# Hybrid gMLP and S5 block: 1024-token supertiles, S5 packed as 8 steps x 16 channels through DRAM, other table setup

## What was changed

- `ST` goes from 512 to 1024 (16 supertiles to 8): each weight block is used for two halves of 512 tokens in turn. 36 blocks of 128 x 2048 in place of 40 of two sizes, a ring of 8 in place of 10; the host lays the float32 weights out as these blocks (`wf`), and the channels of x_b are permuted in the weights.
- S5 input: ScalarE (before: VectorE) copies x_b out of PSUM; it is written to DRAM (`ubd`) and read back as `U8`, whose rows are 8 steps x 16 channels of one group. A group's states then take one matmul of K = 128 for each of re and im (64 output rows, 128 columns). Eight units of four groups go one by one between the V and U tiles, with their own two PSUM banks.
- S5 output: one 128x128 matmul a group (`Kc`), plus K = 64 ones for the states; after its GELU, y goes through DRAM (`gyd`) to be on channel rows again. It moves from behind GB to between the GA/AD tiles.
- GA tiles alternate with AD tiles, GB tiles with BD tiles; the sigmoid gates keep 4 small buffers in place of the whole `tga`.
- x, xT, rs and all S5 transfers are issued from SyncE's queue together with the weights (before: x, xT and rs from ScalarE's and GpSimd's).
- The tables are made by fewer and longer VectorE operations; `Kc` is written from a small table through DRAM by 32 DMAs. x and xT of the first supertile are loaded during the setup.

```diff
-ST = 512
+ST = 1024
-NR = 10
+NR = 8
-    WS = sbuf("WS", [128, 4, 8, 2, 128], BF16)
-    VV = sbuf("VV", [128, 16, 8, 2, 32], BF16)
-    Kc = sbuf("Kc", [128, 4, 8, 128], BF16)
+    WS = sbuf("WS", [128, 16, 2, 128], BF16)
+    VV = sbuf("VV", [128, 16, 2, 128], BF16)
+    Kc = sbuf("Kc", [128, 32, 128], BF16)
...
+        def ub_read(st, T):
+            e.wait_ge(q_ubw[T], 16 * (st + 1))
+            for j in range(8):
+                e.dma_start(out=U8[16 * j:16 * j + 16, T, :, :], in_=ubd[T, :, j, :].rearrange("(h g) c -> h g c", g=8)).then_inc(q_ubr[T], 16)
+        def gy_read(st, T):
+            e.wait_ge(q_gyw[T], 16 * (st + 1))
+            for j in range(8):
+                e.dma_start(out=gy[:, T, 128 * j:128 * j + 128], in_=gyd[T, 16 * j:16 * j + 16, :, :].rearrange("h g c -> (h g) c")).then_inc(q_gyr[T], 16)
...
+        e.wait_ge(d_tab, marks["R"])
+        e.dma_start(out=krd.rearrange("T p w -> p T w"), in_=...).then_inc(q_krw, 16)
+        for gp in range(3, 6):
+            load_w(gp)
+        e.wait_ge(q_krw, 16)
+        for i in range(8):
+            for T in range(4):
+                e.dma_start(out=Kc[16 * i:16 * i + 16, 8 * T:8 * T + 8, :],
+                            in_=krd[T].rearrange("(g h) w -> h g w", g=8)[:, :, 112 - 16 * i:240 - 16 * i]).then_inc(q_krr, 16)
+        e.wait_ge(o_rs, 1)
+        e.dma_start(out=rsd[0].rearrange("c p -> p c"), in_=rs8[:], allow_slow_non_contiguous=True).then_inc(q_rsd, 16)
+        e.wait_ge(q_rsd, 16)
+        e.dma_start(out=rs_bc[:], in_=rsd[0]...to_broadcast([128, ST])).then_inc(q_bc, 16)
...
-        def ws_pair(st, G0):
-            for G in (G0, G0 + 1):
-                for ri in range(2):
-                    for j in range(8):
-                        for s in range(4):
-                            i = e.matmul(bank(s)[:, c0:c0 + 64], lhsT=WS[32 * s:32 * s + 32, G, j, ri, :],
-                                         rhs=ub[32 * s:32 * s + 32, G, 64 * j:64 * j + 64], ...)
+        def s5_in(st, u):
+            e.wait_ge(q_ubr[u // 2], 128 * (st + 1))
+            if u < 2:
+                e.wait_ge(a_ub, 8 * st + 7 + u)
+            else:
+                e.wait_ge(d_rot, 16 * st + 2 * (u - 2) + 2)
+            for a in range(2):
+                q = 2 * u + a
+                for ri in range(2):
+                    for m in range(2):
+                        i = e.matmul(bank(bk)[64 * m:64 * m + 64, o:o + 128], lhsT=WS[:, q, ri, 64 * m:64 * m + 64],
+                                     rhs=U8[:, q // 4, 2 * (q % 4) + m, :], ...)
+        def s5_out(st, T):
+            for g in range(8):
+                e.matmul(bank(4 + g % 2)[...], lhsT=Kc[:, 8 * T + g, :], rhs=U8[:, T, g, :], ...)
+            e.wait_ge(o_hs, 16 * st + 4 * T + 4)
+            for a in range(4):
+                for ri in range(2):
+                    for m in range(2):
+                        i = e.matmul(bank(4 + m)[...], lhsT=VV[64 * m:64 * m + 64, q, ri, :], rhs=hsh[64 * m:64 * m + 64, q, ri, :], ...)
...
+            for C in range(8):
+                wide(gp("V", 0), C, xnT, pr, p_v)
+                if C in (1, 3):
+                    s5_in(st, C // 2)
+            for i in range(16):
+                tile(gp("U", ct // 2), 128 * (ct % 2), 256, 8, xh(h), (4, 5, 2, 3, 0, 1)[i % 6], p_u)
+                if i in (0, 3, 6, 9, 12, 15):
+                    s5_in(st, 2 + i // 3)
...
+            gate_a(0)
+            for i in range(16):
+                if i < 15:
+                    gate_a(i + 1)
+                tile(gp("AD", ct // 2), ..., (6, 7, 2, 3)[i % 4], p_ad, ...)
+                if i in (1, 4, 7, 10):
+                    s5_out(st, i // 3)
...
-        for n in range(9):
...
-            tt(g3(U1), g3(P_("CR")), pr, ALU.mult)
-            tt(g3(U2), g3(P_("CI")), pi, ALU.mult)
-            tt(VR, U1, U2, ALU.subtract)
...
-        for j in range(8):
...
-            tt(g3(U1), g3(BB), pr, ALU.mult)
-            tt(g3(U2), g3(NB), pi, ALU.mult)
-            tt(WR, U1, U2, ALU.add)
...
+        tt(q4(X1), chb(BB[0], 8), pwb(0, 0, 8), ALU.mult)
+        tt(q4(X2), chb(BB[1], 8), pwb(1, 0, 8), ALU.mult)
+        tt(WFr, q4(X1), q4(X2), ALU.subtract)
...
-        while n < 64:
+        while n < 128:
...
-            e.dma_start(out=wsc[blk, :, 0:w].rearrange("p (k c) -> p k c", k=nk), in_=src).then_inc(q_cast[blk], 16)
+        for b in range(NBLK):
+            e.dma_start(out=wsc[b], in_=wf_d[b]).then_inc(q_cast[b], 16)
```

More of the change, by code:

```diff
@@ L103, in build_program @@
[L103 to L106, removed]
+    th = sbuf("th", [128, 4, 512], BF16)
+    tq = sbuf("tq", [128, 2, 512], BF16)
+    s5 = sbuf("s5", [128, 7, 512], F32)
+    ring = [sbuf("ring%d" % i, [128, 2048], BF16) for i in range(NR)]
@@ L150, in sync, with load_x @@
[L150 to L159, removed]
+        def load_x(st, C, n):
+            e.dma_start(out=xin[C % 4][:], in_=x_d[st * ST + 128 * C:st * ST + 128 * C + 128, :]).then_inc(q_xin[C % 4], 16)
@@ new lines, in load_xT, with load_w, ub_write @@
+        def load_xT(st, k):
+            e.dma_start(out=xq[k % 4], in_=xT_d[st, :, k, :]).then_inc(q_xq[k % 4], 16)
+        def load_w(gp):
+            if gp >= nst * NBLK:
+                return
+            if gp < NBLK:
+                e.wait_ge(q_cast[gp], 16)
+            e.dma_start(out=ring[gp % NR][:], in_=wsc[gp % NBLK]).then_inc(q_ring[gp % NR], 16)
+        def ub_write(st, T):
+            e.wait_ge(a_ub, 8 * st + 2 * T + 2)
+            e.dma_start(out=ubd[T], in_=ub[:, T, :].rearrange("p (j c) -> p j c", j=8)).then_inc(q_ubw[T], 16)
@@ new lines, in sync, with next_w @@
+        for k in range(4, 8):
+            e.wait_ge(d_xn, k - 3)
+            load_xT(0, k)
+        for gp in range(6, NR):
+            load_w(gp)
+        for st in range(nst):
+            nxt = st + 1 < nst
+            def next_w(i):
+                if st * NBLK + i + NR < nst * NBLK:
+                    s, v = blk_free(st, i)
+                    e.wait_ge(s, v)
+                    load_w(st * NBLK + i + NR)
+            ub_write(st, 0)
+            next_w(0)
+            ub_write(st, 1)
+            ub_read(st, 0)
+            ub_write(st, 2)
+            ub_read(st, 1)
+            next_w(1)
+            ub_write(st, 3)
+            ub_read(st, 2)
+            ub_read(st, 3)
+            if nxt:
+                for C in range(4):
+                    if st > 0:
+                        e.wait_ge(o_os, 8 * st - 3 + C)
+                    load_x(st + 1, C, 0)
+            for i in range(2, 8):
+                next_w(i)
+            if nxt:
+                for C in (4, 5):
+                    e.wait_ge(a_sq, 8 * (st + 1) + C - 3)
+                    load_x(st + 1, C, 0)
+            next_w(8)
+            if nxt:
+                for C in (6, 7):
+                    e.wait_ge(a_sq, 8 * (st + 1) + C - 3)
+                    load_x(st + 1, C, 0)
+            for i in range(9, 16):
+                next_w(i)
+            gy_write(st, 0)
+            next_w(16)
+            next_w(17)
+            gy_read(st, 0)
+            gy_write(st, 1)
+            next_w(18)
+            gy_read(st, 1)
+            next_w(19)
+            gy_write(st, 2)
+            for C in range(4):
+                e.wait_ge(a_sq, 8 * (st + 2 if nxt else st + 1) - 3 + C)
+                load_x(st, C, 0)
+            gy_read(st, 2)
+            gy_write(st, 3)
+            next_w(20)
+            gy_read(st, 3)
+            next_w(21)
+            if nxt:
+                e.wait_ge(o_rs, st + 2)
+                e.dma_start(out=rsd[(st + 1) % 2].rearrange("c p -> p c"), in_=rs8[:], allow_slow_non_contiguous=True).then_inc(q_rsd, 16)
+            next_w(22)
+            next_w(23)
+            if nxt:
+                e.wait_ge(q_rsd, 16 * (st + 2))
+                e.wait_ge(d_xn, 8 * (st + 1))
+                e.dma_start(out=rs_bc[:], in_=rsd[(st + 1) % 2].rearrange("c p -> (c p)").unsqueeze(0).to_broadcast([128, ST])).then_inc(q_bc, 16)
+                for k in (0, 1):
+                    e.wait_ge(q_gyw[2 * k], 16 * (st + 1))
+                    e.wait_ge(q_gyw[2 * k + 1], 16 * (st + 1))
+                    load_xT(st + 1, k)
+            next_w(24)
+            next_w(25)
+            if nxt:
+                for k in (2, 3):
+                    e.wait_ge(p_gp, 8 * (st + 1))
+                    load_xT(st + 1, k)
+            for i in range(26, 32):
+                next_w(i)
+            for C in range(4):
+                if nxt:
+                    e.wait_ge(d_xn, 8 * (st + 1) + C + 1)
+                    load_xT(st + 1, 4 + C)
+                if C > 0:
+                    e.wait_ge(o_os, 8 * st + C)
+                    load_x(st, 3 + C, 0)
+            e.wait_ge(o_os, 8 * st + 4)
+            load_x(st, 7, 0)
+            for i in range(32, 36):
+                next_w(i)
@@ L182, in tensor @@
[L182 to L191 removed]
```

(157 more changed lines are left out.)

1051 lines of the change are left out of this document (462 added, 589 removed).

## The computation

```python
xn = rmsnorm(x, norm_gain)
u_a, v_a, z_a, x_b, z_b, g_a, g_b = split(xn @ w_in)      # 1024, 1024, 1024, 512, 512, 1024, 1024
# mixer A
v = layernorm(gelu(v_a), ln_g, ln_b)
mixed = einsum('hts,bcshd->bcthd', tril(w_s), v) + b_s     # inside chunks of 128 positions
y_a = (gelu(u_a) * mixed * silu(z_a)) @ w_a_down
# mixer B: h_t = Abar h_{t-1} + Bbar x_b[t];  y_t = Re(C h_t) + D x_b[t], for each group
y_b = gelu(s5_scan(x_b))
p, q = split(y_b @ w_glu)
y_b = (p * sigmoid(q) * silu(z_b)) @ w_b_down
# merge
h = x + (sigmoid(g_a) * y_a + sigmoid(g_b) * y_b) @ w_out
return rmsnorm(h, final_gain)
```

## Baseline

| | before |
|---|---|
| median of 3 runs | 2713.76 us |
| profiled execution: time / span of its slowest core | 2737.45 / 2735.9 us |
| PE busy (matmul) | 2306.9 us, 84% |
| DVE / ACT / POOL busy | 1259.4 / 812.7 / 803.5 us |
| DMA | 465.62 MB, mean 170 GB/s |
| granted TensorE clock, mean by core | 0.915 to 0.937 |

### One profiled run, no edit

The page is one execution under the profiler, slowest core; times in us unless marked ns, Lnnn a source line. Parts: engine busy times, 40 slices in busy tenths (PEclk is TensorE's granted clock), DMA queues, the critical chain, the costliest instruction groups (busy, mean ns, idle before and its releaser), DMA issues.

```text
span 2735.9 us, 52676 instructions; the slowest of 8 cores (2690.1 to 2735.9 us)
## 1 busy us (share of the span) xinstructions
PE 2306.9 (84%) x18640; PEld 1114.7 (41%) x18640; DVE 1259.4 (46%) x2344; ACT 812.7 (30%) x1209; POOL 803.5 (29%) x1056
## 2 busy tenths in 40 slices
PE   0322998989898998989988998988899898989896
PEld 0321444444444444444443443444344443444343
DVE  5661635353535435353625445352543544353452
ACT  0011424242333324232423333242323423232322
POOL 2200424051423324150513324050423315041332
PEclk7556999999999999999999998999999998999998
DMA  9992766767586857676675657566575667656543
GB/s 158 128 112 78 153 198 187 195 187 184 180 172 204 171 187 155 184 210 183 180 154 193 165 194 157 187 163 170 191 176 184 159 188 184 173 183 172 191 122 96
DMA packets 171341, 465.62 MB, mean 170 GB/s; under 512 B 22992, under 2 KB 51792, under 8 KB 170960
## 3 DMA queue, kind: packets, MB, share of 16 engines
q1 hardware_dynamic: 92880, 304.89, 41.5%
q10 hardware_dynamic: 28928, 104.87, 13.7%
q0 software_dynamic: 49280, 52.50, 10.8%
HBM read 447.45 MB, written 52.46 MB: 183 GB/s over the span
## 4 chain that ended last, share of the span: by engine, by line
PE 51%; DMA 20%; DVE 11%; issue 9%; POOL 6%; ACT 2%; DVEq 1%; ACTq 0%; POOLq 0%; SPq 0%
PE psA L197 40%; DMA xin<-x 11%; DMA y<-scr 6%; POOL scr L822 4%; PE psA L299 3%; DVE junk L760 3%; DVE scr L507 2%; PE psA L324 2%; PE psA L328 2%; DVE xnT L661 2%; PE psA L305 2%; DVE xin L507 1%; DVE xin L771 1%; DMA scr<-xT 1%; DVE bn L715 1%
## 5 line engine op out<-in xcount | busy, mean ns | idle before, releaser
L197 PE MATMUL psA<-xnT,ring 128*128 128x512 bf16 x5120 | 1201.2, 392 | 142.8 <-DVE xnT L661 60.0
L197 PEld LDWEIGHTS psA<-xnT,ring 128*128 128x128 bf16 x5120 | 505.2, 100 | 755.5 <-issue 221.7
L875 POOL TENSOR_TENSOR szb<-junk,szb 128x512 bf16<-128x512 bf16 x64 | 73.6, 1150 | 833.4 <-DVE junk L751 833.4
L210 PE MATMUL psA<-ring,vn 128*128 128x512 bf16 x1024 | 228.8, 379 | 15.3 <-DVE vn L763 15.3
L210 PE MATMUL psA<-ring,xnT 128*128 128x512 bf16 x1024 | 223.6, 379 | 0.0
L197 PE MATMUL psA<-gusz,ring 128*128 128x512 bf16 x1024 | 223.6, 379 | 0.0
L751 DVE SCALAR_TENSOR_TENSOR junk<-th,psA 128x512 bf16<-128x512 bf16 x64 | 44.0, 688 | 379.2 <-PE psA L328 378.1
L737 DVE SCALAR_TENSOR_TENSOR vn<-tga,psA 128x512 bf16<-128x512 bf16 x128 | 87.9, 688 | 257.4 <-PE psA L197 257.4
L699 DVE TENSOR_TENSOR_SCAN gt<-RHO,carry,scr 128x64 f32<-128x64 f32 x512 | 169.2, 401 | 47.5 <-POOL s5u L854 39.4
L715 DVE BATCH_NORM_STATS2 bn<-psA 128x6 f32<-128x512 f32 x128 | 82.9, 690 | 222.0 <-ACT psA L406 222.0
L822 POOL TENSOR_TENSOR scr<-xin,fg_bc 128x1024 f32<-128x1024 f32 x64 | 150.5, 2351 | 80.7 <-DMA y<-scr 77.8
(11 more groups left out here) (125 smaller groups left out, 2610.5 us busy)
## 6 DMA issues: line engine op xcount, KB each, us to landing
ring<-wsc SPq DMA_DIRECT2D x512, 512.0 KB, 6.8
xin<-x ACTq DMA_DIRECT2D x128, 512.0 KB
ring<-wsc SPq DMA_DIRECT2D x128, 256.0 KB, 9.3
y<-scr POOLq DMA_DIRECT2D x64, 512.0 KB, 8.7
scr<-xT ACTq DMA_DIRECT2D x48, 512.0 KB, 7.6
wsc<-w_in POOLq DMA_DIRECT2D x24, 512.0 KB, 77.8
xq<-xT ACTq DMA_DIRECT2D x16, 512.0 KB, 13.1
rs_bc<-rsd ACTq DMA_DIRECT2D x16, 256.0 KB, 6.7
```

The costliest lines, as they stand in the source:

```text
L197: i = e.matmul(bank(bk), lhsT=ring[slot][:, 256 * k + o:256 * k + o + 128], rhs=rhs(k), start=(k == 0), stop=(k == nk - 1))
L210: i = e.matmul(bank(pb + hf), lhsT=src[:, k, 128 * C:128 * C + 128], rhs=ring[slot][:, o:o + 512], start=(k == 0), stop=(k == 7))
```

## Timing with the edit

Faster: a run takes 7.0% less time than it did.

The changed kernel takes 2534.05 us (median of 4 executions, 2517.76 to 2628.39) against 2719.59 us: ratio 0.9301, 95% interval 0.92 to 0.9401. The profiled execution took 2517.76 us. Executions in which the cores of one half of the chip show a lower clock than the others are left out of every ratio; here that is 2628.39 us, and the median of the other three is 2522.42 us.

What follows compares the result with a forecast made beforehand. TensorE was taken to bound the kernel after the setup. Setup 158 + PE work 2174 + idle and tail 105 = 2437 us, less 22 us against the median: 2415 us, 8 in 10 between 2330 and 2530.

Steps and rivals of the forecast that it cites:

- a setup of 158 us: Start of the kernel: the first projection was to come at about 158 us, 100 us earlier than before.
- a main part of 2279 us: From the first projection to the end: 2174 us of PE work plus 105 us idle, with the tail.
- S5 matmuls, before: Main part of the old kernel: PE work left after wide matmuls and spatial mixing, about 165 us.
- S5 matmuls, after: Main part of the changed kernel: 1280 matmuls of 128 columns at 0.06 to 0.1 us, 80 to 125 us.
- PE's waits and the tail, after: Main part of the changed kernel: 105 us idle in place of 246, from units between tiles and fewer supertile edges.
- wide matmul: Main part: 9216 matmuls of 512 columns stay as they are, about 0.219 us each, 2018 us.
- the VectorE chain should end near 105 us rather than 190: Setup: VectorE's table operations, at 0.70 us for 512 elements, were to end near 105 us rather than 190.
- S5's saving: Main part: PE work was to fall by 58 us to about 2174 us through the new S5 matmuls.
- starting sum: Old kernel: some 75 us of PE work in the setup, leaving about 2232 us of work and 246 without.
- half the weight traffic gives nothing by itself: Main part: halving the weight traffic alone was to gain nothing, since no wait on the ring showed.
- the fear that the one SyncE queue would hold back the weights: Main part: S5 round trips delay weights 40 us or more a supertile, time near 2750 us; slower by over 1%: 0.04.
- the DRAM trips of S5: Main part: new PE waits were feared behind these trips and GpSimd's output chain; no separate size given.

## Looking back

### Why the prediction was right in direction and wrong in both its parts

The changed kernel is 7% faster because its main part, from the point where TensorE runs without a break, is 313 us shorter: S5's matmuls take 97 us less, TensorE's waits 165 us less, and the rest is put down to the clock. Its setup is 93 us longer, because the weights' casts in large packets hold up the small loads beside them.

The forecast was 2415 us (2330 to 2530). The median of all four executions was 2534.05 us, that of the three in the ratio 2522.42 us, the profiled one took 2517.76 us: at the upper end of the range. It was the sum of a setup of 158 us and a main part of 2279 us. The setup took 351 us, the main part 2165.5 us: the two errors, 193 us too little and 114 us too much, partly cancel, and it is partly luck that the total still came out at the range's end.

| term | forecast | measured |
|---|---|---|
| TensorE runs from | 158 us | 350.7 us |
| S5 matmuls, before | 165 us | 155 us |
| S5 matmuls, after | 80 to 125 us | 58 us |
| PE's waits and the tail, after | 105 us | 39 + 26 us |
| wide matmul | 0.219 us | 0.216 us at full clock |

**The step that failed: "the VectorE chain should end near 105 us rather than 190".** The chain of table operations was sized near enough: about 87 us forecast, 97.5 us measured. But it started at 199.6 us and not near 20 us, since the first thing it needs, three loads of 512 KB, landed 120 to 161 us after their issue (TB in the kernel before: 14.9 us). Cause: the weights' casts, 18.9 MB on GpSimd's queue, now come from contiguous blocks, and go out as 1152 packets (half of them 32 KB and 4.57 us long, half 4 bytes) in place of 31392 small ones of 0.1 us. While casts are under way, each DMA engine lets one packet of the other queue through for one cast packet (1120 and 1120 between 10 and 190 us), so 4 KB rows and 480 B pieces alike come through at one in 2.6 to 3 us. The three loads also stood behind x and xT in SyncE's queue. Put first in it, they landed 30.1, 53.6 and 79.3 us after their issue, and the kernel took 2437.3 us; left behind x and xT, but with the casts held back until they were in, they landed by 28.1 us and the kernel took 2429.87 us, where the next small transfer, a table of 240 KB, then took 84.4 us; issuing the casts three at a time left that at 73.8 us. With the loads first and the same bytes cast in 37321 small packets, TB landed in 13.3 us, the 240 KB table in 12.2 us, PE's first projection came at 211.3 us in place of 337.7 us, and the kernel took 2405.66 us. The forecast had no term for these loads: it let the chain start as in the kernel before. The Trainium skill, "DMA: Bandwidth & Descriptors", section "Queues, rings and completion order", says that each DMA engine takes the queues in turn, a whole packet at a time; the trace agrees on the turns, with 1120 packets of each queue.

**S5's saving was sized too small.** The forecast put 0.06 to 0.1 us on a 128-column matmul, the upper value from the busy time of the spatial group with its overlap; start to start, the timeline shows 0.22 us for 4 of the spatial ones, 0.35 us for the 8 of an S5 unit and 1.10 us for the 24 of an output. S5 went from 155 to 58 us, 97 us less in place of 40 to 85. That this time is on the path was right: the kernel before, with some 131 us of its S5 matmuls left out, took 118 us less. The forecast's starting sum was off as well: it put some 75 us of PE's work into the setup, where the window from 0 to 257.4 us holds 53.3 us, so the main part before had 2253.7 us of busy time and 224.8 us without, not 2232 and 246.

**The waits shrank more than forecast, and took the slow clock with them.** The forecast left 105 us of waits and tail, the time behind PE's last matmul. PE's waits in the main part were 204 us and are 39 us, of which 27.1 us stand ahead of the first S5 unit, for its data from DRAM; the 78.7 us ahead of the 32-row S5 matmuls are gone. So are 34.0 us that the profile put down to issue, 26.5 us of them at the small S5 matmuls; with most of those matmuls left out, the kernel before had 6.4 us of it, in gaps of at most 0.3 us. What part of the shorter waits is owed to the longer supertile and what to the new order of the tiles, no run separates. The forecast had no term for the clock. In the kernel before it fell to half behind the V tiles of nearly every supertile for some 10 us. Behind the edge shown here 48 wide matmuls took 13.05 us, where at full clock they take 10.5 us (window, length, busy PE, PEld, DVE, ACT, POOL, clock, DMA share, GB/s):

```profile
1184.00:1188.00 4.00, 1.83 (x128) 1.76 (x128) 2.40 (x5) 2.94 (x3) 0.88 (x3) 0.59 0.92 327
1188.00:1192.00 4.00, 2.22 (x13) 0.82 (x7) 3.73 (x8) 1.21 (x1) 1.32 (x4) 0.50 0.67 257
1192.00:1196.00 4.00, 4.00 (x13) 1.52 (x12) 3.76 (x10) 0.60 (x1) 1.61 (x2) 0.63 0.02 5
1196.00:1200.00 4.00, 4.00 (x20) 1.85 (x19) 2.77 (x7) 2.77 (x4) 3.60 (x6) 1.00 0.40 116
```

The granted clock is at 0.50 from 1188 to 1192 us, behind the waits, and back at 1.00 from 1196 us on. The Trainium skill, "TensorE: Matmul & The Clock Gate", section "HAM oscillation — how this bites in real kernels", tells of a kernel whose clock falls in each wait between its tiles, so that each next tile starts slow; the trace agrees, with these windows.

The balance of the main part, in us: wide matmuls 9216 x 0.2158 = 1989 in both; spatial 28 in both; S5 155 and 58; waits 204 and 39; tail 22 and 26. That is 2398 of 2478.5 before and 2140 of 2165.5 after; the rest, 80 and 25 us, is put down to the half clock. So the 313 us come from S5's matmuls (97), waits (165) and the clock (55), less 4 for the tail. The first two are read from rows; the clock's share is what remains, not measured by itself. The mean granted clock from the first projection to the tail, 0.95 before and 0.99 after, speaks for a share of about this size. One wait of up to 7.6 us put back into each supertile of the changed kernel cost 73.6 us, 57 us of it the waits themselves (59.9 us in place of 2.5) and some 14 us the slow matmuls behind them.

**What was right:** that half the weight traffic gives nothing by itself fits the traces, as PE waited for no weight block in either's main part (no run tried it alone); the fear that the one SyncE queue would hold back the weights did not come true, and the DRAM trips of S5 cost 27.1 + 6.5 us of PE's waits, half clock aside.

### What to carry to other kernels

Before taking over a transfer's time from an old profile, look at what shares the DMA engines with it and in what packets: a bulk copy made "better" with large packets (here 32 KB) slows every small transfer beside it to one packet for each of its own, and issuing it three blocks at a time hardly helped. Put what the first computation needs ahead of, and apart from, bulk work. Size small matmuls by start-to-start times on the timeline, not by a group's busy time, and charge a wait of TensorE of some microseconds for the slow matmuls behind it as well.

### What the hardware showed that was not expected

- Sharing of a DMA engine between two queues went by packets, one to one, not by bytes: 1120 packets with 18.35 MB beside 1120 with 4.13 MB in 180 us, though half of the first were 32 KB and 4.57 us long and half 4 bytes.
- The number of casts in flight hardly mattered: a table of 512 pieces of 480 B took 84.4 us with all casts issued at once and 73.8 us with three at a time; beside small cast packets 12.2 us, alone 2.7 us.
- Casts in small packets held GpSimd up: it issued the last of 36 at 160 us, against 18.5 us with the large ones. Whether it spent the time on writing them or on waiting for room in the queue is not shown.
- Matmuls of 128 columns with 64 output rows, two to a pair of column halves, ran at 0.044 us each (8 in 0.35 us), less than the 0.055 us of a full-width one of the spatial group.
- After a wait of 7.6 us TensorE's clock was at half for the first 8 wide matmuls, some 4 us, and then full again.
